# Sparse attention values in one fp32r product of split values and split probabilities

## The chip, the cores and the metric

One Trainium2 chip, eight cores. Every core runs the same program on its own share of the queries; nothing is exchanged between them. The metric is the device time of one execution, in microseconds, that of the slowest core. Engines are called by their names: TensorE (PE in the profile, PEld for its weight loads), VectorE (DVE), ScalarE (ACT), GpSimd (POOL) and SyncE (SP, which only issues DMAs here).

## What is computed

One layer of a streaming encoder: RMSNorm, one input projection, two groups of attention heads, an output projection, and a SwiGLU FFN. Group A (8 heads) is dense attention with a mask by chunks. Group B (8 heads of width 64, two key/value heads) attends only to the 256 keys per query that an indexer scores highest. For group B, cut to the essentials:

```python
top_val, top_idx = lax.top_k(score, topk)             # topk = 256, per query
kg, vg = k[top_idx], v[top_idx]
s = einsum('bqjgd,bqnjd->bqjgn', q, kg) * dh ** -0.5
p = softmax(where(valid, s, -inf))
o_b = einsum('bqjgn,bqnjd->bqjgd', p, vg)
o = concat([o_a, o_b], -1) @ w_o
```

## The kernel before

Each core owns two blocks of 128 queries of the prompt (block 0 is from the early half and sees up to 1024 keys, block 1 from the late half and sees up to 2048) and four rows of the sample. It does not gather keys: the sparse mechanism is computed over all keys, with a bias of -1e30 on the keys that were not chosen. The program runs in stages: `project` (key and query projections), `attend_prompt`, `mix_out` (normalisation by the softmax sums, output projection, residual) and `ffn`.

`attend_prompt` first expands latents to keys and values, and then goes through 32 slots, one per segment and head. Segments are dense block 0, dense block 1, sparse block 0, sparse block 1 (slots 0 to 7, 8 to 15, 16 to 23, 24 to 31). A unit is 512 keys: block 0 has two units (one pair), block 1 four (two pairs). For every head the work goes through the engines like this:

- TensorE, `product`: scores of 1024 keys into one of two PSUM tiles `p_s`. In the sparse segments a product has two fp32r matmuls of 512 columns per unit (query high and query low).
- VectorE, `minimum`: scales, adds the bias, writes `prob`, and leaves the row's least value in `negm` (L1771).
- ScalarE, `exps`: the exponential, in place (L1620).
- TensorE, `turn`: transposes a unit in four 128x128 pieces into one of two PSUM tiles `p_t` (L1515).
- ScalarE, `take`: copies the unit to one of two tiles `probt` (L1628).
- TensorE, `add_values`: for each 128 keys one fp32 matmul, the turned probabilities as the stationary operand and the values with a column of ones (65 columns) as the moving one, into `p_o` (L1530). The column of ones gives the softmax sum. The trace records two instructions for each of these fp32 matmuls.
- ScalarE, `take_sums`: after every fourth head it copies `p_o` into `sums` (L1669).

Nothing reorders these at run time: each engine runs its own list, written out in the kernel, and semaphores (`Tally` counts them over segments) are waited for inside that list. TensorE's list in slot s is: the first score product of the next head, the last pair of value products of the head before, the first pair of turns of this head, the second score product of the next head, and, for block 1, the value products of the first pair and the turns of the second. VectorE's list in slot s is: the minima of the next head and, between and behind them, a share of `todo`. These are the steps of the search for the 256th largest index score of block 1, dealt out over the slots by `SEARCH_WEIGHTS`; the last of them fall into slots 16 to 22 (sparse block 0). When the choice is made, GpSimd turns it into a bias (`spread`, L1701 and L1704), and the first minimum of sparse block 1 waits for that (`s_mask`).

GpSimd's list behind `spread(1)` is the splitting of the output weights `w_o` into high and low parts (L1738, L1740). SP loads these weights once dense block 1 has ended.

In `mix_out`, `norm_sums` inverts the sums of all 16 heads and scales the 1024 columns of a block (L1998, L2000). TensorE turns them (L1939), ScalarE takes the high part (L1980), VectorE the low part (L2017), and when all is there, the output projection begins (L52 to L54: three fp32r products for each pair of split operands).

Of the kernel before, what the change touches and what calls it, by code (L numbers as in the profile page):

```python
# [20 lines left out]
P = 128  # L21
# [1294 lines left out]
def attend_tiles(nc, ctx):  # L1316
# [3 lines left out]
    at = {"KA": m.sb("KA", [QK, HA, SEQ]), "VA": m.sb("VA", [P, TP, HA, VA + 1]), "VB": m.sb("VB", [P, TP, NKV, DH + 1])}  # L1320
    with ExitStack() as early:
        ml = Mem(nc, early, "lu")
        lat_hi, lat_lo = [ml.sb("hi1", [P, 2, 512], F32R)], [ml.sb("lo1", [P, 2, 512], F32R)]
    q_hi0, q_lo0 = (m.sb(x, [P, HI, P], F32R) for x in ("q_hi0", "q_lo0"))
# [6 lines left out]
    at["q_hi"], at["q_lo"] = [q_hi0, m.sb("q_hi1", [P, HI, P], F32R)], [q_lo0, m.sb("q_lo1", [P, HI, P], F32R)]  # L1331
# [9 lines left out]
def attend_prompt(nc, io, scr, pre):  # L1341
# [29 lines left out]
    with ExitStack() as ctx:  # L1371
# [14 lines left out]
        probt = [probt_all[:, a, :, :] for a in range(2)]  # L1386
        sums = pre["sums"]
# [14 lines left out]
        p_ix = [p_i, p_o]  # L1402
        negm, half = st[:, 0:32], st[:, 32:34]
# [10 lines left out]
        t_sum = tally("sums_taken", lambda t: H // 4, segs)  # L1414
# [10 lines left out]
        wo_raw, wo_hi, wo_lo = pre["w_o"]  # L1425
# [15 lines left out]
        def _(sp):  # L1441
# [26 lines left out]
            for g in range(NKV):  # L1468
                sp.dma_start(VB[:, :, g, 0:DH], rows(io["p_v"][:, g * DH:(g + 1) * DH])).then_inc(in_vb, 16)
# [6 lines left out]
            for k in range(KD):  # L1476
                sp.dma_start(wo_raw[:, k, :], io["w_o"][k * P:(k + 1) * P, :]).then_inc(s_wo, 16)
# [3 lines left out]
        def _(pe):  # L1481
# [5 lines left out]
            def product(n, h, c):  # L1487
                t = segs[n]
                q = h * t.C + c
                if h == 0 and c == 0:  # L1490
                    if t.sparse:
                        pe.wait_ge(s_qlo[t.n], 1)
                        pe.wait_ge(s_kblo, 2 * TP // 4)
                        pe.wait_ge(in_vb, 16 * NKV)
# [13 lines left out]
            def turn(n, h, u):  # L1508
# [3 lines left out]
                t_pt.wait(pe, n, f - 1)  # L1512
                a, w = t.units[u]
# [5 lines left out]
            def add_values(n, h, u):  # L1519
                t = segs[n]  # L1520
                f = h * t.U + u
                t_pt.wait(pe, n, f + 1)
                if u == 0 and h % 4 == 0:
                    t_sum.wait(pe, n, h // 4)
                a, w = t.units[u]
# [64 lines left out]
            pe.wait_ge(s_ones, 2)  # L1590
# [23 lines left out]
        def _(act):  # L1614
            def exps(n, h):
                t = segs[n]
                t_max.wait(act, n, (h + 1) * t.C)
                for a, w in t.chunks:
                    to = prob[h % 2][:, a:a + w]
# [43 lines left out]
            def take_sums(n, h):  # L1663
                if h % 4 < 3:
                    return
# [732 lines left out]
```

## Time and profile before

| what | us |
|---|---|
| two timed runs | 855.57 and 887.31 |
| their median | 871.44 |
| profiled execution, its own time | 854.02 |
| its span (slowest core, core 2) | 852.2 |

The page of the profiled execution gives, over its span:

```profile
PE 743.6 (87%) x4843; PEld 670.0 (79%) x4843; DVE 475.1 (56%) x916; ACT 393.3 (46%) x668; POOL 274.2 (32%) x327
```

Each entry is an engine's busy time in microseconds, its share of the span, and its number of instructions. All times inside the execution count from the span's start. Busy shares are averages over stages with different limits, so the stage is what has to be read; a dense or sparse head lasts only a few microseconds.

### The profile page before, as it was taken

How to read it: one execution, taken by the hardware profiler on the slowest of the kernel's cores; microseconds unless marked ns; L12 is line 12 of the kernel's file. 1: busy time of each engine (PE TensorE's matmuls, PEld its weight loads, DVE VectorE, ACT ScalarE, POOL GpSimd, SP SyncE). 2: the span in 40 equal slices, each digit the busy share in tenths (PEclk: the TensorE clock that was granted, in tenths of full speed). 3: DMA queues.
4: the chain of work that ended last, by engine and by line, in shares of the span. 5: the costliest groups of instructions: out<-in, count | busy, mean ns of one | idle time of the engine just before them, and what ended most of it. 6: DMA issues, size and time to landing. Idle time of an engine off the chain costs nothing. (4 is left out here: it accounts for less than half of the span.)

```text
span 852.2 us, 12886 instructions; the slowest of 8 cores (837.2 to 852.2 us)
## 1 busy us (share of the span) xinstructions
PE 743.6 (87%) x4843; PEld 670.0 (79%) x4843; DVE 475.1 (56%) x916; ACT 393.3 (46%) x668; POOL 274.2 (32%) x327
## 2 busy tenths in 40 slices
PE   4797799777896586898899999998989999999994
PEld 4696798656786454575677789897889999999994
DVE  4242434144778699966989996432354444444322
ACT  5551344244454454665644546564254434434442
POOL 0132346234246332500110001930044555555550
PEclk9788899787996889999999989999798888888898
DMA  8836535672244280005000014000627565646531
GB/s 257 257 120 194 163 90 144 166 173 77 91 120 152 63 172 25 1 1 99 19 1 1 1 29 171 1 1 8 191 68 206 157 189 150 173 128 171 169 104 51
DMA packets 113526, 92.76 MB, mean 109 GB/s; under 512 B 18188, under 2 KB 102996, under 8 KB 112728
## 3 DMA queue, kind: packets, MB, share of 16 engines
q1 hardware_dynamic: 113464, 91.93, 38.5%
q8 instruction: 39, 0.64, 0.3%
q14 instruction: 23, 0.19, 0.1%
HBM read 81.82 MB, written 8.00 MB: 105 GB/s over the span
## 5 line engine op out<-in xcount | busy, mean ns | idle before, releaser
L1896 POOL TENSOR_TENSOR fw_w_lo<-fh_stage,fw_w_hi 128x1024 fp32r<-128x1024 f32 (+1 forms) x38 | 110.9, 2917 | 122.5 <-ACT fw_w_hi L1889 122.5
L52 PE MATMUL ff_bank<-fh_h_hi,fw_w_hi 128*128 128x260 f32 x352 | 105.1, 299 | 0.8 <-PEq L77 0.8
L54 PE MATMUL ff_bank<-fh_h_hi,fw_w_lo 128*128 128x260 f32 x352 | 105.1, 299 | 0.0
L53 PE MATMUL ff_bank<-fh_h_lo,fw_w_hi 128*128 128x260 f32 x352 | 105.1, 299 | 0.0
L52 PE MATMUL pj_zp<-pj_wk_hi,pj_xt_hi 128*128 128x304 f32 x256 | 88.0, 344 | 16.2 <-DVE pj_wk_lo L1232 11.0
L1628 ACT ACTIVATE pre_probt<-at_p_t 128x512 f32<-128x512 f32 x96 | 52.2, 594 | 74.3 <-PE at_p_t L1515 74.1
L53 PE MATMUL pj_zp<-pj_wk_lo,pj_xt_hi 128*128 128x304 f32 x256 | 85.0, 332 | 0.0
L54 PE MATMUL pj_zp<-pj_wk_hi,pj_xt_lo 128*128 128x304 f32 x256 | 84.4, 330 | 0.0
L1889 ACT ACTIVATE fw_w_hi<-fh_stage 128x2048 fp32r<-128x2048 f32 (+1 forms) x38 | 64.0, 1684 | 33.6 <-PE ff_bank L54 31.9
L798 POOL TENSOR_TENSOR pj_xt_lo<-pj_xt,pj_xt_hi 128x1024 fp32r<-128x1024 f32 x15 | 35.9, 2393 | 129.7 <-ACT pj_xt_hi L828 128.3
L52 PEld LDWEIGHTS ff_bank<-fh_h_hi,fw_w_hi 128*128 128x128 f32 x352 | 74.4, 211 | 1.2 <-issue 1.2
L53 PEld LDWEIGHTS ff_bank<-fh_h_lo,fw_w_hi 128*128 128x128 f32 x352 | 74.4, 211 | 0.0
L54 PEld LDWEIGHTS ff_bank<-fh_h_hi,fw_w_lo 128*128 128x128 f32 x352 | 74.4, 211 | 0.0
L1896 DVE TENSOR_TENSOR fw_w_lo<-fh_stage,fw_w_hi 128x1024 fp32r<-128x1024 f32 (+1 forms) x38 | 44.1, 1163 | 51.9 <-ACT fw_w_hi L1889 51.9
L93 DVE TENSOR_SCALAR_CACHE_REDUCE at_rel<-at_score,pre_bits 128x2048 bf16<-128x2048 f32 x31 | 72.6, 2343 | 0.2
L52 PEld LDWEIGHTS pj_zp<-pj_wk_hi,pj_xt_hi 128*128 128x128 f32 x256 | 55.8, 218 | 19.0 <-issue 17.3
L1620 ACT ACTIVATE at_prob<-at_prob,at_st 128x1024 f32<-128x1024 f32 x48 | 53.3, 1145 | 12.7 <-DVE at_st L1771 12.7
L53 PEld LDWEIGHTS pj_zp<-pj_wk_lo,pj_xt_hi 128*128 128x128 f32 x256 | 55.9, 218 | 0.8
L54 PEld LDWEIGHTS pj_zp<-pj_wk_hi,pj_xt_lo 128*128 128x128 f32 x256 | 55.3, 216 | 0.0
L1530 PEld LDWEIGHTS at_p_o<-at_VA,pre_probt 128*128 128x128 f32 x384 | 47.9, 198 | 8.9 <-issue 7.9
L1515 PE MATMUL at_p_t<-pre_ident,at_prob 128*128 128x128 f32 x384 | 51.2, 277 | 2.4 <-ACT at_prob L1620 2.4
L52 PE MATMUL ff_bank<-fw_a_hi,fw_w_hi 128*128 128x260 f32 x176 | 52.1, 296 | 0.0
(345 smaller groups left out, 1854.2 us busy)
## 6 DMA issues: line engine op xcount, KB each, us to landing
fh_stage<-in_w_gate SPq DMA_DIRECT2D x22, 512.0 KB, 5.1
fh_stage<-in_w_up SPq DMA_DIRECT2D x22, 512.0 KB, 6.3
fh_stage<-in_w_down SPq DMA_DIRECT2D x16, 704.0 KB, 5.0
pj_xt<-in_xT SPq DMA_DIRECT2D x17, 512.0 KB, 4.9
pj_x<-in_x SPq DMA_DIRECT2D x17, 512.0 KB, 4.2
pq_w<-in_w_q SPq DMA_DIRECT2D x11, 512.0 KB, 5.6
wo_raw<-in_w_o SPq DMA_DIRECT2D x8, 512.0 KB, 7.7
out_p_latent<-pj_zk SPq DMA_DIRECT2D x16, 128.0 KB, 1.8
```

Of the source, the lines that this page charges most:

```text
L52: pe.matmul(out, lhs[0], rhs[0], start=start, stop=False)
L53: pe.matmul(out, lhs[0], rhs[1], start=False, stop=False)
L54: return pe.matmul(out, lhs[1], rhs[0], start=False, stop=stop)
L93: step(dve.tensor_scalar(hit, score, thr, 0.0, ALU.is_ge, ALU.add, cnt))
L798: pool.tensor_tensor(xt_lo[n % 2][:, :, :], xt[n % 2][:, :, :], xt_hi[n % 2][:, :, :].bitcast(F32), ALU.subtract).then_inc(s_lo_pool, 1)
L1515: mm = pe.transpose(p_t[t_turn.at(n, f) % 2][:, b * P:(b + 1) * P], prob[h % 2][:, a + b * P:a + (b + 1) * P], ident[:, :])
L1530: mm = pe.matmul(to, probt[t_turn.at(n, f) % 2][:, b, :], vals, start=blk == 0, stop=blk == t.W // P - 1)
L1620: act.activation(to, to, ACT.Exp, bias=negm[:, n * H + h:n * H + h + 1], scale=-1.0).then_inc(t_exp.sem, 1)
L1628: act.activation(probt[a][:, :, :], p_t[a][:, :], ACT.Copy).then_inc(t_pt.sem, 1)
L1889: act.activation(self.w_hi[u % DEPTH][:, 0:w], self.stage[u % DEPTH][:, 0:w], ACT.Copy).then_inc(self.s_whi, 1)
L1896: eng.tensor_tensor(self.w_lo[a][:, at], self.stage[a][:, at], self.w_hi[a][:, at].bitcast(F32), ALU.subtract).then_inc(self.s_wlo[half], 1)
```

## The change

In the sparse segments the value product changes sides. Values are split into an fp32r high and low part and kept next to each other, 64 + 64 columns, as the stationary operand; the turned probabilities are also split into high and low, and both halves, 2 x 128 columns, are the moving operand. One fp32r matmul with 256 columns per 128 keys then gives all four partial products, with the output turned (value columns on partitions, queries along the row). The pieces of it:

- ScalarE's `take` writes the high half; a new step `lows` on VectorE subtracts it from PSUM to get the low half. TensorE waits for both, and a transposition bank is free only after both.
- The column of ones is gone. The softmax sums come from the exponential's accumulator (`accum_out`).
- `take_pair`, new on VectorE, adds the four partial products of two heads; ScalarE's `take_sums` stays for the dense segments only.
- GpSimd splits the loaded values once, after slot 6 in its list.
- `mix_out`: group B's output is already turned, so the inverse sums are spread over 64 columns per head and turned by TensorE instead, and VectorE multiplies the two.
- Tiles move: the loaded `w_o` rows share memory with their low part, the values are loaded where their split lies, and `q_hi0`/`q_lo0` lie elsewhere.

The diff, cut to its core:

```diff
@@ attend_prompt, tensor
                 t_pt.wait(pe, n, f - 1)
+                t_low.wait(pe, n, f - 1 if t.sparse else 0)
...
                 t_pt.wait(pe, n, f + 1)
+                a, w = t.units[u]
+                if t.sparse:
+                    pair = t.n * H // 2 + h // 2
+                    t_low.wait(pe, n, f + 1)
+                    if u == 0 and h % 2 == 0 and pair > 1:
+                        pe.wait_ge(t_pair.sem, 2 * (pair - 1))
+                    if u == 0 and pair == 1:
+                        t_sum.wait(pe, 1, H // 4)
+                    to = p_ix[pair % 2][:, h % 2 * 2 * P:(h % 2 + 1) * 2 * P]
+                    for b in range(w // P):
+                        blk = a // P + b
+                        mm = pe.matmul(to, VB[:, blk, h // (HB // NKV), :, :], probt_b[t_turn.at(n, f) % 2][:, b, :, :],
+                                       start=blk == 0, stop=blk == t.W // P - 1)
+                    mm.then_inc(t_pv.sem, 1)
+                    return
...
-                    vals = VB[:, blk, h // (HB // NKV), :] if t.sparse else VA_[:, blk, h, :]
-                    mm = pe.matmul(to, probt[t_turn.at(n, f) % 2][:, b, :], vals, start=blk == 0, stop=blk == t.W // P - 1)
@@ scalar
+                    if t.sparse:
+                        act.activation(to, to, ACT.Exp, bias=least, scale=-1.0, accum_out=exp_sums[:, t.n, c, h:h + 1]).then_inc(t_exp.sem, 1)
...
+                if t.sparse:
+                    act.activation(probt_b[a][:, :, 0, :], p_t[a][:, :].rearrange("p (b q) -> p b q", q=P), ACT.Copy).then_inc(t_pt.sem, 1)
...
-            take_sums(*slots[-1])
@@ gpsimd
+                if s == 5 + OWN:
+                    pool.wait_ge(in_vb, 16 * NKV)
+                    pool.tensor_copy(VB[:, :, :, 0, :], VB_rows[:, :, :, 1, :]).then_inc(s_vbhi, 1)
+                    pool.wait_ge(s_vbhi, 1)
+                    pool.tensor_tensor(VB[:, :, :, 1, :], VB_rows[:, :, :, 1, :], VB[:, :, :, 0, :].bitcast(F32), ALU.subtract).then_inc(s_vblo, 1)
@@ vector
+            def lows(n, h, pair):
+                t = segs[n]
+                if not t.sparse:
+                    return
+                for u in pair:
+                    f = h * t.U + u
+                    a = t_turn.at(n, f) % 2
+                    t_pt.wait(dve, n, f + 1)
+                    dve.tensor_tensor(probt_b[a][:, :, 1, :], p_t[a][:, :].rearrange("p (b q) -> p b q", q=P),
+                                      probt_b[a][:, :, 0, :].bitcast(F32), ALU.subtract).then_inc(t_low.sem, 1)
+            def take_pair(n, h):
+                t = segs[n]
+                if not t.sparse or h % 2 == 0:
+                    return
+                g = t.n * H // 2 + h // 2
+                t_pv.wait(dve, n, (h + 1) * t.U)
...
+                both = p_ix[g % 2][:, :].rearrange("p (h x q) -> p h x q", x=2, q=P)
+                dve.tensor_copy(halves[:, :, :], both[:, :, 0, :]).then_inc(s_halves, 1)
+                dve.wait_ge(s_halves, 2 * g + 1)
+                dve.tensor_tensor(halves[:, :, :], both[:, :, 1, :], halves[:, :, :], ALU.add).then_inc(s_halves, 1)
+                dve.wait_ge(s_halves, 2 * g + 2)
+                for x in range(2):
+                    at_ = sums[x * DH:(x + 1) * DH, t.n, LAST + h // 2 * P:LAST + (h // 2 + 1) * P]
+                    dve.tensor_tensor(at_, halves[0:DH, x, :], halves[DH:P, x, :], ALU.add).then_inc(t_pair.sem, 1)
...
                 if nxt:
                     minimum(*nxt, 0)
+                if s:
+                    take_pair(*slots[s - 1])
+                lows(n, h, segs[n].pairs[0])
                 if nxt and segs[nxt[0]].C > 1:
...
                     minimum(*nxt, 1)
                     todo = todo[cut:]
+                if segs[n].U > 2:
+                    lows(n, h, segs[n].pairs[1])
                 for do in todo:
                     do()
...
+            take_pair(*slots[-1])
@@ mix_out, tensor
-                pe.wait_ge(s_on, r)
+                if t % 2:
+                    pe.wait_ge(s_on, r)
+                    src = o[r][:, 0:HA * VA]
+                else:
+                    pe.wait_ge(s_spread, r)
+                    src = spread[:, :, :].rearrange("p h d -> p (h d)")
@@ vector
+                dve.tensor_copy(spread[:, :, :], rinv[:, r - 1, HA:HA + HB].unsqueeze(2).broadcast_to([P, HB, DH])).then_inc(s_spread, 1)
...
+            def norm_b(r):
+                dve.wait_ge(s_ot, 2 * r)
+                dve.tensor_tensor(of_b_normed(r), of_b(r), turns[2 * r][0], ALU.mult).then_inc(s_bn, 1)
...
             for r in range(1, 1 + OWN):
                 norm_sums(r)
+                norm_b(r)
```

## Rows read from the trace of the kernel before

**Rows 1.** Busy time by stretch: us, then each engine's busy (instructions), PEclk, DMA, GB/s

```profile
389.00:426.00 37.00, 31.38 (x197) 22.97 (x195) 33.36 (x49) 21.29 (x32) 2.37 (x1) 1.00 0.35 63
...
498.60:505.00 6.40, 6.28 (x27) 6.07 (x28) 6.26 (x9) 2.02 (x5) 0.00 (x0) 0.51 0.00 0
505.00:533.50 28.50, 28.50 (x226) 26.93 (x224) 20.33 (x25) 17.60 (x26) 4.13 (x3) 1.00 0.41 149
533.50:593.70 60.20, 57.81 (x458) 54.26 (x456) 20.16 (x32) 34.93 (x51) 26.80 (x16) 1.00 0.00 1
```

**Rows 2.** Timeline, sparse block 0: start, us, engine, line, operation, [idle before <-releaser]

```profile
497.20 1.26 PE L1515 MATMUL at_p_t<-pre_ident,at_prob 128*128 128x128 f32 x8 [1.43 <-ACT at_prob L1620]
...
505.58 1.23 DVE L1771 CUSTOM_DVE_ANT_0 at_prob<-at_p_s,pre_chosen 128x1024 f32<-128x1024 f32 x1 [0.17 <-DVE pre_bits L98]
...
507.62 1.09 ACT L1628 ACTIVATE pre_probt<-at_p_t 128x512 f32<-128x512 f32 x2
...
510.52 1.04 PE L1515 MATMUL at_p_t<-pre_ident,at_prob 128*128 128x128 f32 x8
...
512.33 1.89 PE L1530 MATMUL at_p_o<-at_VB,pre_probt 128*128 128x65 f32 x16
...
514.06 1.04 PE L1515 MATMUL at_p_t<-pre_ident,at_prob 128*128 128x128 f32 x8
...
517.33 4.42 DVE L108 TENSOR_TENSOR_SCAN at_score<-at_rel 128x2048 f32<-128x2048 bf16 x1
...
527.97 1.22 DVE L1812 TENSOR_TENSOR at_chosen<-at_chosen,at_rel 128x2048 bf16<-128x2048 bf16 x1
...
533.56 1.23 DVE L1771 CUSTOM_DVE_ANT_0 at_prob<-at_p_s,at_chosen 128x1024 f32<-128x1024 f32 x1 [4.37 <-POOL at_chosen L1704]
```

**Rows 3.** Timeline, sparse block 1 and its last copy of sums

```profile
541.16 1.04 PE L1515 MATMUL at_p_t<-pre_ident,at_prob 128*128 128x128 f32 x8
...
541.80 1.09 ACT L1628 ACTIVATE pre_probt<-at_p_t 128x512 f32<-128x512 f32 x2 [2.09 <-PE at_p_t L1515]
...
542.77 2.19 ACT L1620 ACTIVATE at_prob<-at_prob,at_st 128x1024 f32<-128x1024 f32 x2
...
548.24 1.04 PE L1515 MATMUL at_p_t<-pre_ident,at_prob 128*128 128x128 f32 x8
...
593.22 0.39 ACT L1669 ACTIVATE pre_sums<-at_p_o 128x260 f32<-128x260 f32 x1 [1.60 <-PE at_p_o L1530]
```

**Rows 4.** Prices by line: count, ns min/median/max, first and last start, forms

```profile
L1530 PE MATMUL at_p_o<-at_VB,pre_probt x384: 218/275/324, 508.8 to 592.9; 128*128 128x65 f32 x192
...
L2146 ACT ACTIVATION_READ_ACCUMULATOR ff_squares<-ff_bank x12: 185/194/194, 785.9 to 838.0; 128x1 f32 x8, 4x1 f32 x4
...
L2005 DVE TENSOR_TENSOR fh_x<-mx_p_y,fh_x x8: 417/429/429, 606.7 to 630.4; 128x260 f32<-128x260 f32 x8
...
L2010 DVE SCALAR_TENSOR_TENSOR fh_h_lo<-fh_x,mx_g_ffn,fh_h_hi x8: 475/480/2285, 610.2 to 631.4; 128x260 fp32r<-128x260 f32 x8
```

**Rows 5.** Timeline, from the start of `mix_out` into the output projection

```profile
594.57 0.26 DVE L1998 RECIPROCAL mx_rinv<-pre_sums 128x16 f32<-128x16 f32 x1 [11.17 <-PEq L77]
594.86 1.23 DVE L2000 TENSOR_TENSOR mo_o<-pre_sums,mx_rinv 128x1024 f32<-128x1024 f32 x1
...
597.53 1.28 DVE L2017 TENSOR_TENSOR mx_ot_lo<-mx_p_ot,mx_ot_hi 128x512 fp32r<-128x512 f32 x2
...
601.04 0.56 PE L52 MATMUL mx_p_y<-mx_ot_hi,wo_hi 128*128 128x260 f32 x1 [1.50 <-DVE mx_ot_lo L2017]
...
607.36 0.28 PE L54 MATMUL mx_p_y<-mx_ot_hi,wo_lo 128*128 128x260 f32 x1
...
607.48 0.28 PE L52 MATMUL mx_p_y<-mx_ot_hi,wo_hi 128*128 128x260 f32 x1
```

**Rows 6.** Timeline, end of the output projection: GpSimd and VectorE

```profile
623.00 2.40 POOL L1896 TENSOR_TENSOR fw_w_lo<-fh_stage,fw_w_hi 128x1024 fp32r<-128x1024 f32 x1 [28.26 <-ACT fw_w_hi L1889]
...
623.49 2.19 DVE L2010 SCALAR_TENSOR_TENSOR fh_h_lo<-fh_x,mx_g_ffn,fh_h_hi 128x260 fp32r<-128x260 f32 x1
```

More of the change, by code:

```diff
@@ L1386, in attend_prompt @@
         probt = [probt_all[:, a, :, :] for a in range(2)]
+        VB_rows, wo_rows = at["VB_rows"], pre["w_o_rows"]
+        probt_b, halves, exp_sums = pre["probt_b"], pre["halves"], pre["exp_sums"]
         sums = pre["sums"]
@@ L1835, in _ @@
             minimum(0, 0, 0)
-            for s in range(len(slots)):
+            for s, (n, h) in enumerate(slots):
                 nxt = after(s)
@@ L1922, in mix_out, with of_b, of_b_normed, parts @@
         turns = [(pre["o_sample"][:, :, :], 0, slice(0, KD))] + turns
+        def of_b(r):
+            return pre["sums"][:, r - 1, HA * (VA + 1):HA * (VA + 1) + HB * DH // P * P].rearrange("p (k t) -> p k t", t=P)
+        def of_b_normed(r):
+            return o[r][:, HA * VA:D].rearrange("p (k t) -> p k t", t=P)
+        def parts(t):
+            frm, r, _ = turns[t]
+            return of_b_normed(r) if t and t % 2 == 0 else frm
         @block.sync
@@ L1936, in turn @@
                 to, r, ks = turns[t]
-                pe.wait_ge(s_on, r)
-                for k in range(ks.start, ks.stop):
-                    mm = pe.transpose(to[:, k - ks.start, :], o[r][:, k * P:(k + 1) * P], ident[:, :])
+                if t % 2:
+                    pe.wait_ge(s_on, r)
+                    src = o[r][:, 0:HA * VA]
+                else:
+                    pe.wait_ge(s_spread, r)
+                    src = spread[:, :, :].rearrange("p h d -> p (h d)")
+                for k in range(KD // 2):
+                    mm = pe.transpose(to[:, k, :], src[:, k * P:(k + 1) * P], ident[:, :])
                 mm.then_inc(s_ot, 1)
@@ L2248, in build @@
         half = SEQ // OWN
+        with ExitStack() as early:
+            mq = Mem(nc, early, "aq")
+            q0 = {f"q_{x}0": mq.sb(f"q_{x}0", [P, HI, P], F32R) for x in ("hi", "lo")}
         pre |= {"KI": m.sb("KI", [P, SEQ], F32R), "score": m.sb("score", [P, half]), "chosen": m.sb("chosen", [P, half], BF16),
@@ L2264, in build @@
             mw = Mem(nc, early, "wo")
-            pre["w_o"] = [mw.sb("raw", [P, KD, D])] + [mw.sb(x, [P, KD, D], F32R) for x in ("hi", "lo")]
+            with ExitStack() as first:
+                mb = Mem(nc, first, "bv")
+                pre["probt_b"] = [mb.sb(f"probt{a}", [P, 4, 2, P], F32R) for a in range(2)]
+                pre["halves"] = mb.sb("halves", [P, 2, P])
+            mw.sb("unused", [P, KD, D])
+            w_o_hi = mw.sb("hi", [P, KD, D], F32R)
+            with ExitStack() as first:
+                pre["w_o_rows"] = Mem(nc, first, "wr").sb("rows", [P, KD, D])
+            pre["w_o"] = w_o_hi, mw.sb("lo", [P, KD, D], F32R)
         with ExitStack() as early:
```

89 lines of the change are left out of this document (56 added, 33 removed).

## The prediction

> **What bounds the kernel now.** I read the busy table by stretches first, then the timeline inside the stretches that the change touches, then single instructions for prices. The chain that ended last reaches back only into the FFN, so it is silent on this place; but from the output projection on TensorE works almost without a break, and a delay ahead of it goes through to the end.
>
> In the two sparse stretches, 505 to 533.5 us (query block 0, 1024 keys) and 533.5 to 593.7 us (block 1, 2048 keys), TensorE is busy 28.50 of 28.50 and 57.81 of 60.20 us at full clock, VectorE in the second only 20.16 [rows 1]. A head of block 0 repeats every 514.06 - 510.52 = 3.54 us, and its 16 recorded value instructions stand for 1.89 us of that [rows 2]; a head of block 1 takes 548.24 - 541.16 = 7.08 us [rows 3]. So TensorE paces the heads. One thing does not follow TensorE: in block 0 VectorE still carries the end of the threshold search for block 1. Its last step (527.97) goes to GpSimd's two mask instructions, and only then, at 533.56, after 4.37 us of idleness, can VectorE do the first minimum of block 1 [rows 2]. VectorE is busy 20.33 of the 28.5 us before [rows 1]; without those 4.37 us it has 3.8 us to spare there.
>
> **What the change removes.** Per 128-key block two recorded instructions with 65 columns (384 over all [rows 4]; 16 fill 1.89 us, so 0.24 us a block) become one fp32r instruction with 256 columns. The nearest row is the same kind with 260 columns: starts at 607.36 and 607.48, so 0.12 us [rows 5]. 192 blocks x 0.12 = 23 us of TensorE work go. ScalarE loses four copies of sums of 0.39 us [rows 3], off the path.
>
> **What it adds.** (1) Behind each of ScalarE's copies of 512 turned probabilities VectorE must subtract, from PSUM, before the values may be multiplied: 48 subtractions. Two of the same shape in a row took 1.28 us [rows 5]: 0.64 each. (2) Per two heads VectorE combines the halves: a copy and an add of 128x256 out of PSUM (0.43 each, from the 128x260 add [rows 4]) and two adds of 64x128 (0.26, from the small reciprocal [rows 5]; below the 0.43): 1.4 us, eight times. Together 42 us more on VectorE. (3) Each exponential of the sparse part gets an accumulator read, 0.19 us on ScalarE [rows 4]. (4) GpSimd splits the values once, two instructions of 2048 columns, 10 us by the 2.40 us for 1024 [rows 6], during the dense heads, where it has little else; if it came late, the first sparse product would wait for it. The loads of values and of output weights keep their count, bytes and place in SP's queue. Before 505 us VectorE's and TensorE's work is the same: nothing.
>
> **Block 0.** In slots 16 to 22 VectorE gets 14 subtractions (9.0 us) and three combinations (4.1 us): 13.1 us into 3.8 us of room, 9.3 us late. New stalls come on top: the subtractions of a head wait for ScalarE, which waits for the turn, which waits for the values of the head before. After a head's last subtraction that is 0.1 (semaphore) + 0.5 (four matmuls) + 0.64 (turn to copy, 541.16 to 541.80 [rows 3]) + 0.6 (copy) = 1.85 us. A slot in which VectorE has only a minimum (1.2, from 505.58 [rows 2]) leaves 0.65 us of it open, twice; in the first slot the minimum ends at 506.8 and the first copy at 508.2 [rows 2], 1.5 with the semaphore. So 2.8 us, and the search ends 12.1 us late. Behind it queue the mask, the first minimum of block 1 and, in VectorE's order behind that minimum, the subtractions of the last head of block 0, on which TensorE's values wait. TensorE's own need of some 2.9 us a head decides nothing here. Bounds: 9.3 with no new stall, 15 with the stalls doubled.
>
> **Block 1.** Engine sums per head: TensorE 8 x 0.24 (512 columns, twice the price of 260) + 16 x 0.12 (turns: eight in 1.04 with the last one's tail [rows 3]) + 16 x 0.12 = 5.8 us; VectorE 2 x 1.2 + 4 x 0.64 + 0.7 = 5.7. But with two transposition banks and the orders of the three engines, the two units of a pair go round one after the other: 0.1 + 0.5 + 0.64 as above, then copy 0.6 and two subtractions 1.35: 3.2 us a round, two rounds a head, 6.4. Between heads ScalarE has two exponentials (2.19 [rows 3] + 2 x 0.19 = 2.6) after the fourth copy and is free 1.85 us after the last subtraction instead of 1.24: 0.6 more. That is 7.0 us, against 7.08 now: the 1.9 us that TensorE saves per head become waiting. From the first minimum to the last value it is 593.2 - 533.6 = 59.6 us now [rows 2, 3]. Then: 3.7 for two minima with two subtractions between them, 2.6 for the exponentials, 2.0 + 3.2 for the first head, 7 x 7.0 and 0.75 = 61.2, so +1.6. The final combination replaces one copy of 0.39 [rows 3]: +1.1. Bounds for the head: 5.8, the engine sum, which gives -10 over eight, and 7.9, if 256 columns cost the 0.24 of 512, which gives +7.
>
> **A wait behind GpSimd.** The last two adds of a combination read both operands from SBUF. Such an instruction of VectorE, normally 0.48 us (median [rows 4]), took 2.19 us at 623.49, while a GpSimd subtraction begun at 623.00 ran for 2.40 [rows 6]. GpSimd splits the output weights right after the mask, 26.8 us busy with it and its end [rows 1], over two combinations. From these rows I take 1.5 us a combination, 3.0 in all (0 if the phases miss, 6.8 if each add waits out most of a subtraction). The Trainium skill, "SBUF — State Buffer", section "SBUF: two separate sides", gives a reason: VectorE with two SBUF inputs and a GpSimd instruction that reads SBUF share one port pair, and whichever starts first keeps it for its whole instruction. This trace agrees (2.19 against 0.48); with that rule the sum has these 3.0 us, without it none.
>
> **Output projection.** From VectorE's start (594.57) to the first product (601.04) it is 6.47 us now [rows 5]. New order on VectorE: two reciprocals 0.5; the inverse sums spread over 512 columns 0.65; the normalisation of half the heads 0.62 (half of 1.23 [rows 5]); a wait for TensorE's eight turns 1.1; the product with the turned inverse 0.69; the second block the same with one more small add; and only behind both the low halves, 0.18 + 4 x 0.64. That sums to 10.2 us: +3.8, and 0.4 for turns at the low clock: +4.2 (3 to 6). No work of TensorE lies beside it.
>
> **Clock.** TensorE waited 1.43 us before 497.20 and again shortly after [rows 2]; from 498.6 to 505 us its granted clock was 0.51, the lower level of 1.2 GHz [rows 1]. In block 0 it will now wait about 5 us during the 4.42 us count step [rows 2], so the clock may fall there; but VectorE sets the pace, and I take +1 (0 to 4).
>
> **Sum.** 12.1 + 1.6 + 1.1 + 3.0 + 4.2 + 1.0 = 23.0 us. The profiled execution took 854.02 us (span 852.2). Of the two timed runs the lower, 855.57, agrees with it; the median 871.44 lies halfway to the other, 887.31, and the forecast is for an execution like the profiled one: 877 us.
>
> **Rivals.** (a) *The rounds overlap.* If block 1 falls to its engine sums, 5.8 us a head, some 10 us return: 867 us, 1.5% slower. For it: no engine alone needs more. Against it: in each queue values, turn, copy and subtraction of a unit follow one another. (b) *TensorE stays the bound*, and the kernel gets faster: VectorE's additions vanish in its waits, and the 23 us come out less 5 us at the end: 836 us. It decides only if the search is not late, i.e. with additions under 3.8 us in block 0, where the rows give 13.1. VectorE's 40 us without work in block 1 speak for it, but they lie behind the mask. (c) *The low clock stays.* If TensorE, waiting in every round, runs at 1.2 GHz through block 1, each round grows by the 1.1 us of its turn and values: 2.2 us a head, 18 us: 895 us. Against it: from 389 to 426 us TensorE was busy only 31.38 of 37 us and kept 1.00 [rows 1], about the share expected in block 1. The Trainium skill, "TensorE: Matmul & The Clock Gate", section "HAM oscillation — how this bites in real kernels", describes matmul bursts between waits that start slow each time; the fall at 498.6 agrees with it, the stretch from 389 shows waits without one. (d) *The wide product does not do what it should*: at 0.24 us, as 512 columns, no TensorE time is saved: 884 us. Nothing in the rows speaks for it.
>
> **Chances.** Forecast 0.58, with its own range 866 to 888; (a) 0.24; (b) 0.07; (c) 0.07; (d) 0.04. About what a measurement of this kernel can tell from no change is 2%, 17 us, so 871. Of the forecast some 0.12 lies below that. Faster 0.07; same 0.24 + 0.12 = 0.36; slower 0.46 + 0.11 = 0.57. The range for 8 in 10 leaves out (b) and most of (c): 860 (7 under (a), for a search only 9.3 late and a cheap end) to 893.
>
> **What would show it.** Right: the first minimum of block 1 some 12 us later than 533.56 with VectorE nearly full before it; heads of block 1 near 7 us with TensorE idle between turns and ScalarE's exponentials ahead of copies; combinations well over 1.4 us while GpSimd splits weights; over 10 us from the projection's start to its first product. Wrong: heads of block 1 under 6.3 us, a first minimum before 540, or subtractions far from 0.64 us.

## The result and the profile after

| | before | after |
|---|---|---|
| median of all its runs, us | 855.82 (10 runs) | 881.77 (11 runs) |
| profiled execution, us | 854.02 | 876.46 |
| its span, us | 852.2 (core 2) | 874.5 (core 0) |

The changed kernel takes 1.0295 times as long, 95% interval 1.0265 to 1.0324: slower by 3%. Some executions of either kernel run some per cent longer with a lower granted clock; the medians above include them, while this ratio and all that follow leave them out. A second measurement of the same file, beside the later experiments, gave 1.0303 (1.0217 to 1.0389). The profiled execution of the changed kernel lies 5.3 us under its median, that of before 1.8 us, so the 22.3 us between the two spans are a little less than the 26.0 us between the medians.

The page after, its busy row, and three stretches of core 0, which answer to [rows 1]:

```profile
PE 737.8 (84%) x4651; PEld 655.6 (75%) x4651; DVE 518.9 (59%) x1003; ACT 394.0 (45%) x688; POOL 281.5 (32%) x328
```

```profile
498.00:505.00 7.00, 7.00 (x55) 6.32 (x54) 6.79 (x11) 3.79 (x8) 0.00 (x0) 1.00 0.00 0
505.00:545.00 40.00, 26.84 (x141) 22.47 (x140) 32.16 (x48) 16.27 (x28) 4.23 (x3) 0.83 0.31 105
545.00:612.00 67.00, 52.01 (x320) 43.39 (x320) 51.84 (x87) 34.92 (x65) 26.86 (x17) 0.95 0.00 1
```

Sparse block 0 now fills 40 us in place of 28.5, and in it TensorE is busy 26.84 of 40 us where it was busy all the time. VectorE has become the engine that others wait for. In block 1 TensorE is down to 52 of 67 us. The granted clock is 0.83 and 0.95 where it was 1.00.

VectorE, TensorE and GpSimd of core 0, in order of time (a selection), from the minimum of the second head of block 0 to the first output product (columns as in [rows 2]):

```profile
504.39 1.22 DVE L1803 CUSTOM_DVE_ANT_0 at_prob<-at_p_s,pre_chosen 128x1024 f32<-128x1024 f32 x1
...
518.92 1.29 DVE L1847 TENSOR_TENSOR bv_probt<-at_p_t,bv_probt 128x512 fp32r<-128x512 f32 x2 [0.82 <-ACT bv_probt L1655]
520.13 4.41 DVE L108 TENSOR_TENSOR_SCAN at_score<-at_rel 128x2048 f32<-128x2048 bf16 x1
528.07 2.05 PE L1544 MATMUL at_p_i<-bv_probt,at_VB 128*128 128x256 f32 x8 [5.18 <-issue]
531.64 0.69 DVE L1847 TENSOR_TENSOR bv_probt<-at_p_t,bv_probt 128x512 fp32r<-128x512 f32 x1 [1.93 <-ACT bv_probt L1655]
544.96 1.23 DVE L1803 CUSTOM_DVE_ANT_0 at_prob<-at_p_s,at_chosen 128x1024 f32<-128x1024 f32 x1 [4.36 <-POOL at_chosen L1732]
550.57 2.29 DVE L1866 TENSOR_TENSOR pre_sums<-bv_halves 64x128 f32<-64x128 f32 x2
557.35 1.22 DVE L1803 CUSTOM_DVE_ANT_0 at_prob<-at_p_s,at_chosen 128x1024 f32<-128x1024 f32 x1
560.23 1.30 PE L1544 MATMUL at_p_i<-bv_probt,at_VB 128*128 128x256 f32 x8
563.85 1.22 DVE L1803 CUSTOM_DVE_ANT_0 at_prob<-at_p_s,at_chosen 128x1024 f32<-128x1024 f32 x1
565.47 1.05 POOL L1770 CAST wo_hi<-wr_rows 128x1024 fp32r<-128x1024 f32 x1
565.90 3.19 DVE L1866 TENSOR_TENSOR pre_sums<-bv_halves 64x128 f32<-64x128 f32 x2
566.60 2.34 POOL L1772 TENSOR_TENSOR wo_lo<-wr_rows,wo_hi 128x1024 fp32r<-128x1024 f32 x1
569.91 1.68 PE L1544 MATMUL at_p_o<-bv_probt,at_VB 128*128 128x256 f32 x8 [3.33 <-issue]
571.38 1.91 PE L1525 MATMUL at_p_t<-pre_ident,at_prob 128*128 128x128 f32 x8
574.80 1.23 DVE L1803 CUSTOM_DVE_ANT_0 at_prob<-at_p_s,at_chosen 128x1024 f32<-128x1024 f32 x1 [0.15 <-PE at_p_s L1494]
581.17 1.22 DVE L1803 CUSTOM_DVE_ANT_0 at_prob<-at_p_s,at_chosen 128x1024 f32<-128x1024 f32 x1
583.22 0.61 DVE L1866 TENSOR_TENSOR pre_sums<-bv_halves 64x128 f32<-64x128 f32 x2
588.32 1.22 DVE L1803 CUSTOM_DVE_ANT_0 at_prob<-at_p_s,at_chosen 128x1024 f32<-128x1024 f32 x1
594.81 1.22 DVE L1803 CUSTOM_DVE_ANT_0 at_prob<-at_p_s,at_chosen 128x1024 f32<-128x1024 f32 x1
608.10 1.30 PE L1544 MATMUL at_p_o<-bv_probt,at_VB 128*128 128x256 f32 x8 [1.07 <-DVE bv_probt L1847]
611.98 0.20 DVE L2087 RECIPROCAL mx_rinv<-pre_sums 128x8 f32<-128x8 f32 x1 [1.01 <-PEq L77]
615.38 0.69 DVE L2103 TENSOR_TENSOR mo_o<-pre_sums,mx_p_ot 128x512 f32<-128x512 f32 x1 [2.06 <-PE mx_p_ot L2025]
622.91 0.56 PE L52 MATMUL mx_p_y<-mx_ot_hi,wo_hi 128*128 128x260 f32 x1 [3.37 <-DVE mx_ot_lo L2120]
```

The reader is to see four intervals here.

| from, to | before [rows 2, 3, 5] | after | difference |
|---|---|---|---|
| minimum of the second head of block 0, first minimum of block 1 | 27.98 | 40.57 | +12.6 |
| first minimum of block 1, end of the last value products | 59.6 | 64.4 | +4.8 |
| from there to VectorE's start in `mix_out` | 1.4 | 2.6 | +1.2 |
| that start, first output product | 6.47 | 10.93 | +4.5 |

They sum to 23.1 us. The spans differ by 22.3: the stages before run 1.2 us shorter on this core, and what follows takes 0.4 longer. Over the eight cores the first interval is 25.8 to 28.0 us before and 40.6 to 42.1 after, the second 59.6 and 64.4 to 64.8; so a difference of about 1.5 us in the first interval, seen on one core, tells little.

Among the minima of block 1 (L1803 with `at_chosen`, here only a head's first) lies the price of a head: 6.50 us without a combination (557.35 to 563.85, 588.32 to 594.81), 7.15 with one (581.17 to 588.32), and 10.95 where the last two adds of a combination took 3.19 us in place of 0.61 (563.85 to 574.80). Behind that wait TensorE had idled 3.33 us, and its next eight turns, at 571.38, took 1.91 us where they take 1.04 [rows 3].

### The profile page after: what moved, and what is told of

It is laid out like the page before. It is cut to its first block and busy times, and to the rows that moved or that the text cites. A ratio compares the mean times of both kernels' runs of the same rounds, so it can differ in the third digit from the quotient of the medians.

```text
span 874.5 us, 12662 instructions; the slowest of 8 cores (863.7 to 874.5 us)
## 1 busy us (share of the span) xinstructions
PE 737.8 (84%) x4651; PEld 655.6 (75%) x4651; DVE 518.9 (59%) x1003; ACT 394.0 (45%) x688; POOL 281.5 (32%) x328
## 5 line engine op out<-in xcount | busy, mean ns | idle before, releaser
L52 PE MATMUL pj_zp<-pj_wk_hi,pj_xt_hi 128*128 128x304 f32 x256 | 86.0, 336 | 17.9 <-ACT pj_wk_hi L926 11.2
L1957 ACT ACTIVATE fw_w_hi<-fh_stage 128x2048 fp32r<-128x2048 f32 (+1 forms) x38 | 63.9, 1682 | 33.5 <-PE ff_bank L54 31.8
L1525 PE MATMUL at_p_t<-pre_ident,at_prob 128*128 128x128 f32 x384 | 54.4, 288 | 2.7 <-ACT at_prob L1646 2.4
L53 PEld LDWEIGHTS pj_zp<-pj_wk_lo,pj_xt_hi 128*128 128x128 f32 x256 | 54.0, 211 | 0.7
L53 PE MATMUL ff_bank<-fw_a_lo,fw_w_hi 128*128 128x260 f32 x176 | 51.5, 293 | 0.0
L54 PE MATMUL ff_bank<-fw_a_hi,fw_w_lo 128*128 128x260 f32 x176 | 51.5, 292 | 0.0
```

Of the source, the lines that this page charges most:

```text
L52: pe.matmul(out, lhs[0], rhs[0], start=start, stop=False)
L53: pe.matmul(out, lhs[0], rhs[1], start=False, stop=False)
L54: return pe.matmul(out, lhs[1], rhs[0], start=False, stop=stop)
L1525: mm = pe.transpose(p_t[t_turn.at(n, f) % 2][:, b * P:(b + 1) * P], prob[h % 2][:, a + b * P:a + (b + 1) * P], ident[:, :])
L1957: act.activation(self.w_hi[u % DEPTH][:, 0:w], self.stage[u % DEPTH][:, 0:w], ACT.Copy).then_inc(self.s_whi, 1)
```

## The experiments

The theory: four things, each with its own place. VectorE's added work makes the search late; in block 1 the chain turn, copy, subtraction, value product paces the heads and takes back what TensorE saves; adds with two SBUF inputs wait behind GpSimd; and `mix_out` needs one trip more per block. Against it stood that the wide product is not cheap at all, that the low clock sets the pace, and that the subtractions alone explain everything. Beside the three sets of experiments the kernel before had medians of 842.6, 848.7 and 852.4 us, not the 855.8 of the table, so all are read by their ratio to before, measured in the same set, against 1.0295 for the changed kernel; 0.01 is 8.5 us. "First minimum" is the first interval of the table.

**Subtractions alone, on the kernel before.** The 48 subtractions go into a tile that nobody reads; a transposition bank comes free only behind them, and so does the tile of turned probabilities that they read (for a later copy of ScalarE's); the value products don't wait.

```diff
+ t_low.wait(pe, n, f - 1 if t.sparse else 0)          # in turn()
+ t_low.wait(act, n, f - 1)                            # in take(), sparse only
+ dve.tensor_tensor(KI[:, a*512:(a+1)*512], p_t[a][:, :], probt[a]..., ALU.subtract).then_inc(t_low.sem, 1)
```

> The kernel before, with one part of the change alone: VectorE's 48 subtractions behind ScalarE's copies, into a tile that nobody reads; a transposition bank is free only after its subtraction, but the values do not wait for it. Theory (VectorE's time in block 0 makes the search late): 9.0 us of subtractions into 3.8 us of room, first minimum of block 1 5 to 8 us later than before, heads of block 1 still near 7.1 us: 861 to 864 us. Rival (only the waits of values for low halves cost): 856 us, as before.

Measured: 1.0142 (1.0119 to 1.0165), 12 us, more than the theory's 5 to 8. On core 2 the first minimum is 8.6 us later (VectorE's minima, then TensorE behind the first of them):

```profile
505.31 1.22 DVE L1775 CUSTOM_DVE_ANT_0 at_prob<-at_p_s,pre_chosen 128x1024 f32<-128x1024 f32 x1 [0.16 <-DVE pre_bits L98]
...
541.89 1.22 DVE L1775 CUSTOM_DVE_ANT_0 at_prob<-at_p_s,at_chosen 128x1024 f32<-128x1024 f32 x1 [4.35 <-POOL at_chosen L1708]
545.45 1.22 DVE L1775 CUSTOM_DVE_ANT_0 at_prob<-at_p_s,at_chosen 128x1024 f32<-128x1024 f32 x1
556.23 1.22 DVE L1775 CUSTOM_DVE_ANT_0 at_prob<-at_p_s,at_chosen 128x1024 f32<-128x1024 f32 x1
563.32 1.22 DVE L1775 CUSTOM_DVE_ANT_0 at_prob<-at_p_s,at_chosen 128x1024 f32<-128x1024 f32 x1
```

```profile
543.18 0.80 PE L1485 MATMUL at_p_s<-at_KB,at_q_hi 128*128 128x512 f32 x1 [3.52 <-DVE at_st L1775]
545.05 3.51 PE L1532 MATMUL at_p_o<-at_VB,pre_probt 128*128 128x65 f32 x16
```

```profile
541.89:556.23 14.34, 13.05 (x67) 12.09 (x67) 8.66 (x15) 5.61 (x8) 14.02 (x9) 0.64 0.00 0
```

That is 541.89 - 505.31 = 36.6 against 27.98 us; over the eight cores it is 34.0 to 36.6 against 25.8 to 28.0, a mean of 7.7 later. By the prediction's own way of counting, 9.0 of subtractions less 3.8 of room plus 2.8 of stalls would be 8.0; what had been expected of the run was too low. From the third head on (556.23) block 1 goes at 7.09 us, as before. So the subtractions cost nothing there, but in block 0 nearly their full length. The rest of the 12 us lies at the start of block 1, which takes 63.9 us in place of 59.6: TensorE, kept waiting 3.52 us by the late minimum, then ran at a mean granted clock of 0.64, its 16 value instructions in 3.51 us where they take 1.89 [rows 2]. On core 2 all of the 4.3 us lies in TensorE's work of this stretch; seven cores lose 4.0 to 4.6 us there, the eighth 1.6. A late search is paid a second time by the clock.

**Subtractions nearly taken out of the changed kernel.** From the second head of each segment on they cover one column of each 128.

```diff
- dve.tensor_tensor(probt_b[a][:, :, 1, :], ...)
+ few = P if h == 0 else 1
+ dve.tensor_tensor(probt_b[a][:, :, 1, 0:few], ...)
```

> Changed kernel with the subtraction for the low half of the turned probabilities cut to one column per 128 from the second head of each sparse segment on; the low half is then a stale one, so the kernel leaves out most of the low products' meaning, and no other work. Theory (the subtraction makes the search late and lies in every round of a head): 14 or so subtractions of 0.64 us become about 0.1 us in block 0, so the first minimum of block 1 comes near 537 us in place of 544.96, and a round of block 1 loses two subtractions' 1.1 us and comes to what ScalarE and TensorE allow, 5.4 to 5.9 us a head in place of 6.5. Together 13 to 15 us less than the changed kernel: ratio to the kernel before 1.012 to 1.016. Rival (the heads of block 1 are not paced by that chain but by the copies and combinations): only the first 8 us, heads still 6.5 us, ratio 1.020. Second rival (the added time is in the combinations and the end): under 4 us, ratio above 1.025.

Measured: 1.0172 (1.0106 to 1.0238), 11 us less than the changed kernel, between the theory and its first rival. The first minimum takes 35.3 to 38.2 us over the eight cores (expected near 33, that is 537 - 504.39), so only some 4 of the 8 us came. The heads of block 1 did what the theory said: 5.84 us without a combination, 6.10 with one, both without a wait behind GpSimd, where the changed kernel has 6.50 and 7.15; and TensorE is then busy without a gap. VectorE on core 3, and the busy times of a head there without a combination:

```profile
497.56 1.23 DVE L1803 CUSTOM_DVE_ANT_0 at_prob<-at_p_s,pre_chosen 128x1024 f32<-128x1024 f32 x1 [0.22 <-PE at_p_s L1494]
...
522.70 0.17 DVE L1848 TENSOR_TENSOR bv_probt<-at_p_t,bv_probt 128x4 fp32r<-128x4 f32 x1 [1.76 <-ACT bv_probt L1655]
...
534.42 1.22 DVE L1803 CUSTOM_DVE_ANT_0 at_prob<-at_p_s,at_chosen 128x1024 f32<-128x1024 f32 x1 [4.36 <-POOL at_chosen L1732]
```

```profile
571.56:577.40 5.84, 5.84 (x42) 5.09 (x41) 3.14 (x8) 4.31 (x9) 0.00 (x0) 1.00 0.00 0
```

The instruction is down to 0.17 us, but it still stands in VectorE's list and waits for ScalarE's copy: 5.4 us of such waits in this interval (1.43, 1.18, 0.32, 1.76, 0.69), where the changed kernel has 2.9 (0.82, 1.93, 0.16). A short instruction in the same place gave its time back as a longer wait, and the search steps behind it stayed late. In block 1 the 5.84 us are TensorE's own time for a head: the chain with the subtractions holds it 0.66 us above that.

**The last steps of the search taken out**, in the changed kernel and in the one before. Block 1's choice is then every score at or above the threshold; what is left out is the choice among equal scores (the 4.41 us scan and three other instructions over all 2048 scores, 9.3 us of VectorE).

```diff
+ return steps[:-4] + [(steps[-4][0], choose)] + idle + [...]   # block 1: choose = (score >= threshold)
```

> The changed kernel, without the tie steps of block 1's search (equal, running count, first, join: 9.3 us of VectorE in block 0); the choice is every score not under the threshold, so exact ties are not cut to 256. Theory (the late search sets the start of block 1): the first minimum of block 1 comes some 10 us sooner, 40.6 us after the minimum of the second head of block 0 becomes about 30: 872 us. Rival (the rounds of turn, copy, subtraction and values hold block 0 anyway): under 3 us, 879 to 882.

> The kernel before with the same tie steps left out (the choice is every score not under the threshold). Theory: TensorE paces block 0, so only its idle microsecond or two at the start of block 1 can go: 853 to 855 us. Rival (the search sets the pace there already before the change): 9 us less, 847.

Measured: the changed kernel 1.0166 (1.0115 to 1.0216), 11 us less, as expected; the kernel before 0.9954 (0.9909 to 0.9998), 4 us less, with an interval from nearly 0 to 8 that does not decide between its theory and its rival. The traces do: in the kernel before the first minimum comes after 24.7 us in place of 28.0 (core 2), but block 1 then takes 61.6 in place of 59.6, so little over 1 us is gained there, as the theory had it. In the changed kernel the first minimum comes after 28.2 to 31.1 us on seven cores, near the 30 expected, and block 1 does not grow (62.0 to 63.2 us on all cores). The same work is worth several times as much where VectorE is late. Core 4, the slowest, came only to 34.3 us. With the mask done early, GpSimd splits the output weights inside block 0, and two combinations there now wait for it (VectorE and GpSimd of core 4):

```profile
523.69 3.15 DVE L1866 TENSOR_TENSOR pre_sums<-bv_halves 64x128 f32<-64x128 f32 x2
...
535.34 2.92 DVE L1866 TENSOR_TENSOR pre_sums<-bv_halves 64x128 f32<-64x128 f32 x2
```

```profile
534.68 2.38 POOL L1772 TENSOR_TENSOR wo_lo<-wr_rows,wo_hi 128x1024 fp32r<-128x1024 f32 x1
```

**Value products twice.** Every value product of the sparse segments is issued a second time; group B's output doubles.

```diff
+ for again in range(2):
      mm = pe.matmul(to, VB[...], probt_b[...], start=blk == 0 and not again, stop=... and again == 1)
```

> The changed kernel with every sparse value matmul issued twice into the same sum, so that group B's output doubles: TensorE has back the 23 us that the change saved. Theory (rounds and VectorE set the pace): nothing in block 0, where TensorE waits; in block 1 half a microsecond in each of 16 rounds, heads from 6.5 to 7.5 us: 888 to 890. Rival (TensorE's time counts in full): 905. Second rival (a busier TensorE keeps its clock): 882 or less.

Measured: 1.0483 (1.0447 to 1.052), 16 us more than the changed kernel, between the theory and the rival. TensorE and VectorE of block 1 on core 0:

```profile
567.12 2.15 PE L1545 MATMUL at_p_i<-bv_probt,at_VB 128*128 128x256 f32 x16
569.11 1.04 PE L1525 MATMUL at_p_t<-pre_ident,at_prob 128*128 128x128 f32 x8
571.21 2.15 PE L1545 MATMUL at_p_i<-bv_probt,at_VB 128*128 128x256 f32 x16 [0.15 <-DVE bv_probt L1848]
```

```profile
563.40 1.22 DVE L1804 CUSTOM_DVE_ANT_0 at_prob<-at_p_s,at_chosen 128x1024 f32<-128x1024 f32 x1
...
571.58 1.21 DVE L1804 CUSTOM_DVE_ANT_0 at_prob<-at_p_s,at_chosen 128x1024 f32<-128x1024 f32 x1
```

A head takes 571.58 - 563.40 = 8.18 us, 1.68 more than 6.50: sixteen products take 2.15 where eight took 1.30, twice a head. All eight products of a pair lie in the round, not the last four, as the expected half microsecond a round had assumed. Block 0, which was to stay as it was, grew by some 2 us (first minimum 42.2 to 45.3). This run alone does not tell the chain from a full TensorE, which is busy 7.89 of the 8.18 us. The run without the subtractions does: with the changed kernel's products, a head takes 5.84 us there, so at 6.50 TensorE is not what sets the pace.

**One operand from PSUM in every add.** The combination becomes a copy and four adds of 64 partitions, each with one operand in PSUM.

```diff
- dve.tensor_tensor(at_, halves[0:DH, x, :], halves[DH:P, x, :], ALU.add)
+ dve.tensor_tensor(halves[0:DH, :, :], both[DH:P, :, 1, :], halves[0:DH, :, :], ALU.add)
+ dve.tensor_tensor(at_, both[DH:P, x, 0, :], halves[0:DH, x, :], ALU.add)
```

> The changed kernel with the combination of the halves written so that every add has one operand in PSUM and one in SBUF (five instructions instead of four). Theory (adds with two SBUF operands wait for GpSimd's instruction): the last adds of the two combinations that meet the splitting of weights fall from 2.3 and 3.2 us to 0.6, TensorE's long waits behind them go, and 4 to 6 us come out: ratio to the kernel before 1.023 to 1.025 instead of 1.0295. Rival (the slack of VectorE hides them): within 1 us, 1.029.

Measured: 1.0275 (1.0245 to 1.0305); the interval overlaps the changed kernel's, so by time alone nothing is told apart. The trace of core 2 tells it:

```profile
550.10 1.22 DVE L1803 CUSTOM_DVE_ANT_0 at_prob<-at_p_s,at_chosen 128x1024 f32<-128x1024 f32 x1 [4.37 <-POOL at_chosen L1732]
...
556.15 0.62 DVE L1868 TENSOR_TENSOR pre_sums<-at_p_o,bv_halves 64x128 f32<-64x128 f32 x2
...
570.26 0.62 DVE L1868 TENSOR_TENSOR pre_sums<-at_p_i,bv_halves 64x128 f32<-64x128 f32 x2
```

Both pairs of adds beside GpSimd's splitting take 0.62 us, and block 1 takes 60.9 us in place of 64.4 (60.9 to 61.4 over the cores). But each combination is 0.45 us longer, and in block 0, where GpSimd splits nothing, the first minimum takes 43.5 us on this core (506.64 to 550.10) and 42.0 to 43.5 over all, in place of 40.6 to 42.1: 1.4 us more, as much as three longer combinations. The cure for one place was in part paid in the other.

**The output stage turned round.** VectorE normalises both blocks first and takes low halves as they come ready; each block has its own tile for the spread inverse sums.

```diff
+ for r in (1, 2): norm_sums(r)
+ low_part(0)
+ for r in (1, 2): norm_b(r); low_part(2 * r - 1)
+ low_part(2); low_part(4)
```

> The changed kernel with VectorE's order before the output projection turned round: the sums of both blocks first (two tiles for the spread inverses), then each product with the turned inverse with its low half. Theory (VectorE's order, with waits for TensorE in it, makes the 10.9 us ahead of the first product): 7.5 to 8.5 us, about 3 us less, ratio 1.026. Rival (the first product waits for something else, weights or turns): no change, 1.029.

Measured: 1.0262 (1.0196 to 1.0328), on the expected value, though its interval covers the changed kernel's. On core 2 of its trace VectorE's start to the first product is 615.58 to 623.32, 7.74 in place of 10.93 us, inside the forecast for the run.

**Four tiles for split probabilities.** TensorE turns the next pair of units before the values of the last, and VectorE's combination stands behind the subtractions.

```diff
- probt_b ... for a in range(2)
+ probt_b ... for a in range(4)
- t_pv.wait(act, n, f - 1)
+ t_pv.wait(act, n, f - (3 if t.sparse else 1))
```

> The changed kernel with four tiles of split probabilities instead of two, TensorE turning the next pair before it multiplies the last one, and the combination behind the subtractions in VectorE's list: the value products leave the round. Theory (rounds of turn, copy, two subtractions and values set the 6.5 us of a head of block 1): the head falls to the largest engine sum, 5.8 us, 5 to 7 us in all, ratio 1.021 to 1.024; block 0 stays late. Rival (VectorE's or ScalarE's own time sets the head): under 1 us, 1.029.

Measured: 1.0246 (1.0221 to 1.027), 4 us less; the interval just touches the changed kernel's. A head after GpSimd's splitting and the start of the next (VectorE of core 0), and eight value products with nothing to wait for:

```profile
587.86 1.22 DVE L1812 CUSTOM_DVE_ANT_0 at_prob<-at_p_s,at_chosen 128x1024 f32<-128x1024 f32 x1
...
593.95 1.23 DVE L1812 CUSTOM_DVE_ANT_0 at_prob<-at_p_s,at_chosen 128x1024 f32<-128x1024 f32 x1 [0.37 <-PE at_p_s L1494]
```

```profile
584.71 1.20 PE L1544 MATMUL at_p_i<-bv_probt,at_VB 128*128 128x256 f32 x8
```

A head takes 6.09 us without a combination and 6.59 with one (581.27 to 587.86), where the changed kernel has 6.50 and 7.15; TensorE goes on to its next product at 585.75, 1.04 us after the eight began. The head does not reach the 5.8 us of the engine sums: at 588.08 TensorE waits 1.23 us for ScalarE's exponentials. The two waits behind GpSimd were still there (adds of 2.09 and 2.69 us), as they should be, and the heads ahead of 581.27 took 7.64 to 10.22 us on this core.

**Three edits together**, then the same without the last search steps.

> The three edits together. Theory: their savings add up, 12 to 15 us, ratio 1.012 to 1.016, since each takes away a different wait and the late search stays. Rival (they share the same slack): no more than the best of them alone, 1.021 or higher.

> Changed kernel with all the edits that saved something: one PSUM operand in each add of a combination, the turned-round order of VectorE in the output stage, four tiles for split probabilities with the turn ahead of the values, and no tie steps in block 1's search (which leaves out the choice among equal scores). If the savings add as before (1.0168 with the first three; the tie steps were worth 1.3 per cent of the changed kernel), the ratio to the kernel before is 1.003 to 1.007, still not faster than the kernel before without its tie steps (0.995). Rival (the late search was all that was left of the loss, and the saved TensorE time now comes through): under 0.997.

Measured: 1.0168 (1.0138 to 1.0198) with the three, just above the expected 1.012 to 1.016; 1.0016 (0.9949 to 1.0083) without the search steps as well. The second is a little under the expected 1.003 to 1.007, with an interval that reaches past it on both sides; it is level with the kernel before and not faster. On its core 0 the first minimum takes 27.5 us, a little under before's 27.98, block 1 takes 58.7 us, and VectorE's start in the output stage to the first product 7.5. VectorE starts there (583.94) 3.0 us after the last value product (580.91), against 1.4 before [rows 3, 5]. So with the search no longer late, what the whole change buys in block 1 is 0.9 us against the kernel before as it was (0.5 to 1.9 over the cores), and the end costs 2.7. Against the kernel before without the same search steps, block 1 is 2.9 us shorter (61.6) and the first interval 2.8 longer (24.7). The kernel before without the same search steps stands at 0.9954 and remains the fastest seen; that result belongs to the leaner choice, not to this change.

**The changed kernel once more**, as the mark for the last runs.

> The changed kernel once more, unaltered, on the chip of the other runs of this call, as the mark that the edits are held against. Expected ratio to the kernel before 1.027 to 1.032, as in its first measurement; a ratio outside that would mean that the savings and losses of the experiments have to be counted from another mark.

Measured: 1.0303 (1.0217 to 1.0389). The first minimum takes 40.6 to 42.1 us over its eight cores, block 1 64.4 to 64.7, the output stage 10.9, as in the first measurement.

## Why the prediction came out as it did, step by step

The forecast was 877 us, slower, for an execution like the profiled one of before; that of after took 876.46, the least of its eleven, and the median is 881.77, 26.0 above before's. That 877 and 876.46 lie so close is in part luck: two terms missed by more than 2 us, one upwards and one downwards, and the term for the clock can't be told from the others. What holds is the main cause, the late search, with its size.

- **The search late, 12.1: measured 12.6.** The prices hold: a subtraction 0.64 (two in 1.29), a copy and an add 0.42 each, the last two adds 0.61 together (0.52 had been taken). VectorE's busy time between the two minima rose from 19.98 to 32.73 us, and its waits stayed at 8: of before's room 3.1 us were used up, and 2.9 us of new waits for ScalarE's copies took its place (2.8 predicted, partly in other slots). Two runs show the cause: subtractions alone bring 8.6 us on core 2, and the search's own last steps, taken out, bring back 11 us of the time.
- **The rounds, +1.6: measured -0.7.** A head was to take 7.0 us, and takes 6.50. The member that failed is ScalarE's two exponentials "2 x 0.19" longer for the accumulator read. The read is there, 0.20 us, but the next exponential begins before it ends, and the two (556.49 to 558.77) take 2.28 us, not 2.6:

```profile
556.49 1.15 ACT L1644 ACTIVATE at_prob<-at_prob,at_st 128x1024 f32<-128x1024 f32 x1
557.53 0.20 ACT L1644 ACTIVATION_READ_ACCUMULATOR at_prob<-at_prob,at_st 128x1 f32 x1
557.62 1.15 ACT L1644 ACTIVATE at_prob<-at_prob,at_st 128x1024 f32<-128x1024 f32 x1
558.77 1.09 ACT L1655 ACTIVATE bv_probt<-at_p_t 128x512 fp32r<-128x512 f32 x2
```

  From one exponential to the next it is 1.13 us, against 1.095 before (two in 2.19 [rows 3]), and the copies follow each other at 3.25 us a round, the predicted 3.2. Another member had been left out: a combination in the middle of a head stretches it by 0.65 us (7.15 against 6.50), three times behind the first head. So seven heads came 3.5 us cheaper and 2.0 dearer, and the first round 0.8 sooner than its 8.3 us: together 2.3. Block 1 without its waits behind GpSimd, 64.4 - 1.7 - 3.8 = 58.9 us, is 0.7 shorter than before, not 1.6 longer. The mechanism, that the chain and not TensorE sets the pace, is shown by the runs that shorten the chain and leave TensorE its work: 5.84 us a head with the subtractions cut and 6.09 with four tiles, against 6.50. But the chain lies only 0.66 us above TensorE's own time for a head.
- **The wait behind GpSimd, 3.0: measured 5.5.** The two combinations beside the splitting lost 1.7 us (2.29 - 0.61) and 3.8 (a head of 10.95 in place of 7.15): of the latter 2.6 is the pair of adds itself, and the other 1.2 goes with the low clock behind it (turns and values of 1.91 and 1.68 us where they take 1.04 and 1.30). The prediction had the place and the kind, and priced the second case too low, within its 0 to 6.8: at 1.5 us a combination, while each of the two adds met a GpSimd instruction of its own. Of the 3.19 us the second add alone is 2.39:

```profile
566.70 2.39 DVE L1866 TENSOR_TENSOR pre_sums<-bv_halves 64x128 f32<-64x128 f32 x1
```

  The first began beside the cast of 565.47, the second beside the subtraction of 566.60, and ended 0.15 us after it. With one operand from PSUM the wait is gone. The Trainium skill, "SBUF — State Buffer", section "SBUF: two separate sides", names two SBUF inputs against a GpSimd instruction that reads SBUF; this case's rows agree on both sides of the condition, 3.19 us with two and 0.62 with one.
- **The final combination, 1.1: measured 1.2. The output stage, 4.2: measured 4.5.** The order on VectorE was the main cause: turned round it gives back 3.2 us. The size came right by two misses: VectorE's two waits for turns were 2.06 us each, where 1.1 each and 0.4 for the low clock had been taken (TensorE's granted clock in this stage was 0.50), and the rest of the chain took 6.8 us in place of 8.0.
- **The clock, 1.0: not separable.** The granted clock fell to 0.83 in block 0, where it had been 1.00, and TensorE's waits are the new thing there. In that block it mostly waits for VectorE, so the 12.6 us of the search contain what it costs; how much stays open. In block 1 it shows on core 0 most plainly after the 3.33 us of idleness, in the turns of 571.38; what it can cost there the first experiment shows, 4.3 us. The prediction read the fall at 498.6 as following waits of TensorE, first of 1.43 us. The same 1.43 us stand ahead of that stretch after the change (496.15), and the clock keeps 1.00 from 498 to 505 us: the waits alone don't explain the fall. Rival (c) did not come: the mean over the block is 0.95, and the three heads from 574.80 to 594.81 take 6.4 to 7.2 us.
- **Rival (a)**, heads at their engine sums by overlapping rounds, did not come: a round takes 3.25 us, as predicted, and what a head lies under the forecast is the 0.6 us put down to the exponentials, which came to nothing. The four-tile run, built to make the rounds overlap, reached 6.09. **Rivals (b) and (d)** are out: TensorE is not the bound in either block, and a wide product costs 0.13 us (eight from 584.71 to 585.75), not 0.24.
- **TensorE's saving, 23 us, was over-sized.** The 1.89 us of 16 recorded value instructions hold the tail of the last; up to the next turn it is 514.06 - 512.33 = 1.73 us [rows 2]. Against 1.04 for eight wide products that is 0.69 us for eight blocks, some 17 us for 192, and 1.2 us a head of block 1 (7.08 to 5.84), not 1.9. The sum did not rest on it, as the saving was taken to become waiting.

So the gain was there as work: 192 blocks became cheaper, by some 17 us. In block 0 it went off the path, as VectorE was the late engine there. In block 1 a head could have lost 1.2 us and lost 0.6, as the subtraction and its handshake took the rest, and the combinations and their waits behind GpSimd took more than that.

## What to carry to other kernels

Before moving work from one engine to another, look for the stretch in which the receiving engine also carries something with a due date: its average share (56% here) says nothing about that, and a few microseconds of room there decide (3.8 us here). A step that waits for another engine costs an in-order list its wait as well as its length, so making it shorter may give less than its length (some 4 of 8 us here); placing it where its input is long ready is what this points to, though no run here tried that in block 0 alone. And where VectorE and GpSimd work at the same time, give each small VectorE instruction one operand from PSUM if it can have it, but count the extra instructions in the stretches where GpSimd is quiet.

## What the runs showed of the hardware that was not expected

- An accumulator output on ScalarE's exponential cost 0.04 us from one to the next, though its read is recorded with 0.20 us.
- Two adds of 0.3 us each, beside GpSimd's casts of 1.05 us and subtractions of 2.34 to 2.40 us, took up to 3.19 us together: more than one such subtraction is long, as each add met an instruction of its own. Where GpSimd's work moved with the mask, the waits moved with it.
- The granted clock of block 0 fell from 1.00 to 0.83 (0.83 to 0.87 over the eight cores, each in its own first interval) although TensorE was still busy 26.84 of 40 us; 31.38 of 37 us in an earlier stretch had kept 1.00 [rows 1]. The longest single wait in block 0 was 5.18 us, beside the 4.41 us scan.
- With the subtractions alone, a wait of 3.52 us was followed by a stretch of 14.34 us at a mean granted clock of 0.64, which cost 4.3 us on top of the 8.6 us of the late search.
